# Paged attention: where the transposes of the last period's probabilities stand in TensorE's order

## The chip, the core and the metric

The kernel runs on one core of a Trainium2 chip. The metric is the time of one execution on the device in microseconds (us); lower is better. The kernel before takes 3054.34 us, the median of three runs (3053.44 to 3055.99).

## The reference

The kernel computes one inference step of a two-layer decoder: projections, a short convolution, latent attention over a prompt of 1024 tokens and over a paged cache, a second mixer with convolution and gating, and two feed-forward blocks. The change touches only the paged attention of the eight decoding sequences. Each has 8 new tokens and 8 heads, so 64 query rows, and 64 pages of 128 cached keys. A key has a latent part of 256 numbers, which is the value too, and a rotary part of 32:

```python
def online_update(carry, sc, v):
    m, l, acc = carry
    m_new = jnp.maximum(m, jnp.max(sc, axis=-1))
    alpha = jnp.exp(m - m_new)
    p = jnp.exp(sc - m_new[..., None])
    l_new = l * alpha + jnp.sum(p, axis=-1)
    acc_new = acc * alpha[..., None] + jnp.einsum('bhst,btr->bhsr', p, v.astype(jnp.float32))
    return (m_new, l_new, acc_new)
```

Here `sc` is the product of the queries with the latent part of the keys plus that with the rotary part, scaled, and `v` is the latent part. All of it is in float32.

## The kernel before

`stage_paged` works in 32 periods, h = 0 to 31. A period takes two sequences at once (partitions 0 to 63 and 64 to 127 hold their 64 query rows each) and 1024 keys of each; eight periods finish a pair of sequences. Each engine has its own stream of instructions, in program order, and they meet in semaphores. In a period:

- GpSimd starts the gathers of pages by indirect transfers (line 2691), two of them, and in some periods two more for the rotary parts (line 2697). The pages of a later period are gathered once the scores of a certain earlier one are done (line 3133), so a finished period of scores starts the next gathers.
- VectorE turns the keys in blocks of 32 by 32: `turn` makes two large transposes (line 2701) and two small ones (line 2704) for each half of a period's keys. There are three slots for turned keys. The second half of the next period's keys goes where the scores just finished have read from, so it follows the maximum of the scores directly, and the next scores wait for it (`turned`, `kturned`).
- TensorE makes the scores, `scores(h)` at line 3165: nine score products, eight for 32 numbers each of the latent part and one for the rotary part. Each of the nine has 8 matmul calls on tiles of 32 by 64, and a float32 call counts twice in the trace, so a period has 144 of them (16 for each of the nine). They accumulate in four banks of PSUM, `S_`, which exist once: the scores wait for the exponentials of the period before.
- VectorE takes the maximum (line 3289) and makes the bias (lines 3291, 3293). ScalarE makes the exponentials of the whole period from `S_` into `pr` (line 3252).
- TensorE transposes `pr` in eight pieces of 128 by 128 into PSUM, `turn_p(h)` at line 3177. It waits for the exponentials, and for the copy of the transposes before.
- ScalarE copies them to SBUF, `pt` (line 3243).
- TensorE multiplies them with the pages, `values(h)` at line 3193, 32 in the trace, and VectorE adds the result into the accumulator (lines 3300, 3304).

TensorE runs this one period out of step: after the scores of period h come the values of period h - 1. The maximum and the exponentials of period h run beside these values. TensorE's order is written out by hand in the loop at lines 3207 to 3210. After it, the transposes and values of the last period follow, then the output of the stage, and `stage_tail` goes on with the output projection.

Of the kernel before, what the change touches and what calls it, by code (L numbers as in the profile page):

```python
# [3052 lines left out]
def stage_paged(c, ckv, ctok, qlat, qpe, yb, ring, w_next, first):  # L3053
# [12 lines left out]
    with Stage(nc) as cm:  # L3066
# [39 lines left out]
        def page(g, e):  # L3106

            return units[g // 2 % NSETS][e][:, g % 2 * G4:g % 2 * G4 + G4, :]

        @block.sync  # L3110
        def _(sp):
            def rows(i):
                u, e = i % 2, slice(2 * i, 2 * i + 2)
                if i >= 2:
                    sp.wait_ge(scored, NH_ * (i - 1))
                for a in range(4):
                    load_rows(sp, q9[u], qlat, e, a, q_in[u])
                sp.dma_start(q9[u][:, NCH, :, :], qpe[:, e, :, :].rearrange("p b h t -> p b (h t)")).then_inc(q_in[u], 16)

            rows(1)  # L3120
            rows(2)
            rows(3)
            sp.wait_ge(scored, H)
            sp.dma_start(wkv, c.w_kv_up[0].rearrange("(k p) n -> p k n", p=P)).then_inc(wkv_in, 16)
            sp.wait_ge(valued, 2 * (H - 2) + 2)
            for t in range(2):
                sp.dma_start(ring[0][t][:, :].rearrange("p (k n) -> p k n", k=KD), w_cols(w_next, t * P)).then_inc(w_in[t], 16)
# [21 lines left out]
        @block.tensor  # L3149
        def _(pe):  # L3150
            def scores(h):
                i = h // NH_
                lo, hi = sorted((2 * h % 3, (2 * h + 1) % 3))
                pair = slice(lo, hi + 1, hi - lo)
                pe.wait_ge(q_in[i % 2], 272 * (i // 2) + 272)
                pe.wait_ge(turned, 2 * h + 2)
                pe.wait_ge(kturned, 2 * h + 2)
                if h >= 1:
                    pe.wait_ge(exped, h)
                for n in range(NCH + 1):  # L3160
                    for a in range(4):
                        rows = slice(32 * a, 32 * a + 32)
                        for e in range(2):
                            keys = cT[rows, pair, e, :, 32 * n:32 * n + 32] if n < NCH else kT[rows, pair, e, :, :]
                            ins = pe.matmul(S_[64 * e:64 * e + 64, a, :].rearrange("p (s j i) -> p s j i", s=2, j=G4),
                                            q9[i % 2][rows, n, e, :], keys, start=(n == 0), stop=(n == NCH))
                ins.then_inc(scored, 1)

            def turn_p(h):
                u = h % 2  # L3170
                pe.wait_ge(exped, h + 1)
                if h == 0:
                    pe.wait_ge(own_copied, 1)
                else:
                    pe.wait_ge(pt_set, h)
                for j in range(2 * G4):
                    ins = pe.transpose(PT_[:, j // G4, j % G4 * P:(j % G4 + 1) * P], pr[:, j * P:(j + 1) * P], c.ident)
                ins.then_inc(pt_turned, 1)

            def values(h):  # L3180
                u = h % 2
                pe.wait_ge(pt_set, h + 1)
                if h == H - 1:
                    pe.wait_ge(pt_half, 1)
                if h == 0:
                    pe.wait_ge(own_ready, 1)
                if h >= 2:
                    pe.wait_ge(summed, h - 1)
                for j in range(2 * G4):
                    g = 2 * h + j // G4  # L3190
                    m = P * (j if 2 * h % 3 < (2 * h + 1) % 3 else (j + G4) % (2 * G4))
                    for e in range(2):
                        ins = pe.matmul(O_[u][64 * e:64 * e + 64, :], pt[:, m + 64 * e:m + 64 * e + 64],
                                        page(g, e)[:, j % G4, :], start=(j == 0), stop=(j == 2 * G4 - 1))
                    if j % G4 == G4 - 1:
                        ins.then_inc(valued, 1)

            scores(0)
            for i in range(NPAIR):
                ins = pe.transpose(ownT[:, i * P:(i + 1) * P], own_p[:, i, :], c.ident)  # L3200
            ins.then_inc(own_turned, 1)
            pe.wait_ge(own_copied, 1)
            for i in range(NPAIR):
                ins = pe.matmul(ownO[i], own_pt[:, i, :], ctok[:, :], start=True, stop=True)
            ins.then_inc(own_valued, 1)

            for h in range(1, H):
                turn_p(h - 1)
                scores(h)
                values(h - 1)  # L3210
            def turn_o(pairs, ready):
                pe.wait_ge(o_ready, ready)
                for k in range(2):
                    for i in pairs:
                        ins = pe.transpose(c.ps[:, k, i * P:(i + 1) * P], acc[:, i, k * P:(k + 1) * P], c.ident)
                ins.then_inc(o_turned, 1)

            turn_p(H - 1)
            turn_o(range(NPAIR - 1), 1)
            values(H - 1)  # L3220
            pe.wait_ge(o_copied, 1)
            turn_o((NPAIR - 1,), 2)

            pe.wait_ge(o_copied, 2)
            pe.wait_ge(wkv_in, 16)
            for h in range(NH):
                e = 64 * (h % 2)
                for k in range(2):
                    ins = pe.matmul(c.ps[e:e + 64, 2 + h % 2, (h // 2) * NSA:(h // 2 + 1) * NSA],
                                    wkv[:, k, h * P + NOPE:(h + 1) * P],  # L3230
                                    olat[:, k, h, :, :].rearrange("p b t -> p (b t)"), start=(k == 0), stop=(k == 1))
            ins.then_inc(y_made, 1)
# [1036 lines left out]
```

## Time and profile before

| | us |
|---|---|
| median of three runs | 3054.34 |
| profiled execution | 3060.39 |
| its span, first to last instruction | 3058.60 |
| TensorE busy in the span (matmuls) | 2833.5 |
| VectorE, ScalarE, GpSimd busy | 1741.8, 1080.1, 1214.7 |

The profile is of one execution. PE is TensorE's matmuls and PEld its weight loads, which overlap them; DVE is VectorE, ACT ScalarE, POOL GpSimd. In a row of a timeline stand the start, the time that the group of equal instructions takes, the engine, the line of the kernel, the operation, what is written from what, the shape, the count and, in brackets, how long the engine was idle before it and what released it. "issue" means that the engine waited for nothing that the profile shows.

### The profile page before, as it was taken

The numbers are of one execution on the slowest core, as the hardware profiler recorded it, in microseconds if no ns is written. First come the engines' busy times: TensorE is split into PE (matmuls) and PEld (weight loads), VectorE is DVE, ScalarE is ACT, GpSimd is POOL, SyncE is SP. The second block draws the span as 40 slices with busy tenths as digits, with TensorE's granted clock in tenths as the row PEclk, the third lists the DMA queues.
The fourth block names the chain that finished last, engine by engine and source line by source line (L and its number), as shares of the span: only waits on it lengthen the run. The fifth ranks groups of instructions, "written<-read, shape, count | busy, mean of one in ns | idle before, by whom it ended". The sixth has DMA issues, their size and how long they took to land. (4 is left out here: it accounts for less than half of the span.)

```text
span 3058.6 us, 60317 instructions
## 1 busy us (share of the span) xinstructions
PE 2833.5 (93%) x24873; PEld 2580.9 (84%) x24873; DVE 1741.8 (57%) x3025; ACT 1080.1 (35%) x2174; POOL 1214.7 (40%) x835
## 2 busy tenths in 40 slices
PE   6999899888987989999999997987998999999996
PEld 4888676566666989999999986977998999999996
DVE  5331245566765586666653256888387666664234
ACT  5511026522223553333321034765453333331112
POOL 2411147622223544444433134875544444443202
PEclk8999989999998999999999998999999999999998
DMA  9555300166663322232265232201432232346422
GB/s 313 174 194 191 116 22 1 60 226 229 233 222 94 102 80 100 89 111 99 102 230 186 73 123 76 65 17 31 120 96 85 87 113 88 114 159 214 144 81 81
DMA packets 232380, 377.88 MB, mean 124 GB/s; under 512 B 14506, under 2 KB 155179, under 8 KB 223652
## 3 DMA queue, kind: packets, MB, share of 16 engines
q1 hardware_dynamic: 200092, 253.95, 25.3%
q0 software_dynamic: 11776, 75.50, 6.8%
q10 hardware_dynamic: 20240, 44.57, 4.0%
q8 instruction: 199, 3.26, 0.4%
q14 instruction: 73, 0.60, 0.1%
HBM read 298.71 MB, written 73.28 MB: 122 GB/s over the span
## 5 line engine op out<-in xcount | busy, mean ns | idle before, releaser
L796 PE MATMUL ps<-HS,w_split 128*128 128x272 f32 x1920 | 272.2, 292 | 22.6 <-ACT sg L1053 10.3
L796 PEld LDWEIGHTS ps<-HS,w_split 128*128 128x128 f32 x1920 | 252.9, 190 | 28.3 <-ACT sg L1053 15.0
L812 PE MATMUL ps<-HS,w_ring 128*128 128x272 f32 x1920 | 273.0, 288 | 0.0
L812 PEld LDWEIGHTS ps<-HS,w_ring 128*128 128x128 f32 x1920 | 253.7, 189 | 0.0
L2317 PEld LDWEIGHTS ps<-HS_in,w_split 128*128 128x128 f32 x1728 | 222.6, 191 | 27.7 <-issue 16.4
L2317 PE MATMUL ps<-HS_in,w_split 128*128 128x272 f32 x1728 | 233.4, 294 | 9.2 <-DVE HS_in L2536 9.1
L1791 DVE TENSOR_TENSOR Y<-Y,ps 128x272 f32<-128x272 f32 x256 | 112.2, 438 | 224.6 <-PE ps L812 224.6
L1389 POOL TENSOR_TENSOR w_split<-w_raw,w_split 128x512 fp32r<-128x512 f32 x120 | 170.5, 1433 | 156.0 <-ACT w_split L1045 156.0
L767 PE MATMUL ps<-HS,w_ring 128*128 128x272 f32 x1344 | 179.0, 294 | 22.3 <-PEq L161 12.1
L767 PEld LDWEIGHTS ps<-HS,w_ring 128*128 128x128 f32 x1344 | 174.6, 192 | 24.9 <-POOLq L1438 12.3
L1389 POOL TENSOR_TENSOR w_ring<-w_raw,w_ring 128x512 fp32r<-128x512 f32 x40 | 61.6, 1539 | 269.9 <-ACT w_ring L1045 269.9
L3564 PE MATMUL ps<-HS,w_ring 128*128 128x272 f32 x1032 | 139.5, 298 | 14.6 <-ACT Y L3738 9.0
L3564 PEld LDWEIGHTS ps<-HS,w_ring 128*128 128x128 f32 x1032 | 136.6, 196 | 16.2 <-ACT Y L3738 9.2
L1389 POOL TENSOR_TENSOR hid<-w_raw,hid 128x512 fp32r<-128x512 f32 x80 | 105.2, 1335 | 90.1 <-ACT hid L1045 90.1
L796 PE MATMUL ps<-HS,w_ring 128*128 128x272 f32 x960 | 135.0, 290 | 4.6 <-DVE sg L1657 4.6
L796 PE MATMUL ps<-w_ring,w_split 128*128 128x272 f32 x960 | 135.3, 290 | 0.8 <-DVE sg L1657 0.8
L1385 POOL TENSOR_TENSOR Y<-Y,x_part 128x544 f32<-128x544 f32 x54 | 84.8, 1576 | 129.0 <-DVE Y L1525 107.4
L796 PE MATMUL ps<-HS,hid 128*128 128x272 f32 x960 | 133.4, 288 | 0.5 <-DVE sg L1621 0.5
L796 PEld LDWEIGHTS ps<-HS,w_ring 128*128 128x128 f32 x960 | 127.0, 190 | 5.0 <-DVE sg L1657 5.0
L796 PEld LDWEIGHTS ps<-w_ring,w_split 128*128 128x128 f32 x960 | 127.2, 191 | 1.2 <-DVE sg L1657 1.2
L812 PE MATMUL ps<-HS,w_split 128*128 128x272 f32 x768 | 127.3, 302 | 0.0
L796 PEld LDWEIGHTS ps<-HS,hid 128*128 128x128 f32 x960 | 125.2, 188 | 0.8 <-DVE sg L1621 0.7
(496 smaller groups left out, 6429.0 us busy)
## 6 DMA issues: line engine op xcount, KB each, us to landing
hid_spill<-hid SPq DMA_DIRECT2D x40, 1088.0 KB, 7.3
w_mod_half<-w_mod_in SPq DMA_DIRECT2D x40, 1024.0 KB, 6.2
HS<-hid_spill ACTq DMA_DIRECT2D x32, 1088.0 KB, 11.4
w_raw<-w_ffn_gate_in SPq DMA_DIRECT2D x44, 512.0 KB, 6.4
w_raw<-w_ffn_up_in SPq DMA_DIRECT2D x44, 512.0 KB, 6.1
w_raw<-w_ffn_down_in SPq DMA_DIRECT2D x44, 512.0 KB
x_part<-x_spill SPq DMA_DIRECT2D x54, 272.0 KB, 2.8
x_spill<-Y SPq DMA_DIRECT2D x12, 1088.0 KB, 5.8
```

The lines of the kernel that those rows point to most:

```text
L767: ins = pe.matmul(bank(n), wt[:, a, k, :], HS[:, e, k, qs(q)], start=(k == 0 and j == 0), stop=(k == KD - 1 and j == 2))
L796: ins = pe.matmul(psum(U.banks(u)[b]), part_slot(j, a)[:, k, :], token_part(n, j, e)[:, k, :], start=(j < 3 and k == 0 and i == 0), stop=( ...
L812: ins = pe.matmul(down_bank(n), slots[DOWN_SLOT[t]][:, a, d * P:(d + 1) * P], hid_cols(k, t, q)[:, e, :], start=(t == lo and j == 0), stop ...
L1385: pool.tensor_tensor(y, y, xc[:, 2 * (i % 2):2 * (i % 2) + 2, :], ALU.add).then_inc(x_added[p], 1)
L1389: pool.tensor_tensor(part_slot(j, 1), part_from(j), part_slot(j, 0).bitcast(F32), ALU.subtract).then_inc(part_lo, 1)
L1791: dve.tensor_tensor(Y[:, d, qs(q)], Y[:, d, qs(q)], down_bank(n), ALU.add).then_inc(freed, 1)
L2317: ins = pe.matmul(bank(n), wt[:, a, k, :], HS[:, e, k, qs(q)], start=(k == 0 and j == 0), stop=(k == KD - 1 and j == 2))
L3564: ins = pe.matmul(bank(n)[:, 0:Q], weights(slot(t), a, k), HS[:, e, k, qs(q)], start=(k == 0 and i == 0), stop=(k == KD - 1 and i == 2))
```

## The change

In each pass of the loop for h = 1 to 31, the transposes of the probabilities of period h - 1 no longer precede the scores of period h. They stand within them, behind the fifth and ahead of the sixth of the nine score products.

```diff
@@ -3158,6 +3158,8 @@
                 if h >= 1:
                     pe.wait_ge(exped, h)
                 for n in range(NCH + 1):
+                    if n == 5 and h >= 1:
+                        turn_p(h - 1)
                     for a in range(4):
                         rows = slice(32 * a, 32 * a + 32)
                         for e in range(2):
@@ -3205,7 +3207,6 @@
             ins.then_inc(own_valued, 1)
 
             for h in range(1, H):
-                turn_p(h - 1)
                 scores(h)
                 values(h - 1)
             def turn_o(pairs, ready):
```

## Rows read from the trace of the kernel before

**Rows 1.** The page: busy time and share of the span for each engine.
```profile
PE 2833.5 (93%) x24873; PEld 2580.9 (84%) x24873; DVE 1741.8 (57%) x3025; ACT 1080.1 (35%) x2174; POOL 1214.7 (40%) x835
```

**Rows 2.** By windows: the paged stage, then part of a long period; columns in the first line.
```profile
core 0: us, PE busy (x) PEld busy (x) DVE busy (x) ACT busy (x) POOL busy (x), PEclk, DMA share, GB/s
616.00:945.00 329.00, 298.45 (x5708) 213.89 (x5708) 227.24 (x401) 75.84 (x126) 80.63 (x85) 0.96 0.60 214
...
758.40:763.40 5.00, 2.09 (x42) 1.59 (x50) 0.00 (x0) 0.00 (x0) 0.00 (x0) 0.81 0.08 25
```

**Rows 3.** Waits of 614 to 945: total us, times, longest us.
```profile
DVE run L3289 <- PE ps L3165: 100.7, 32, 8.6
...
ACT ckv L3243 <- PE ps L3177: 73.8, 31, 3.3
...
PE ps L3165 <- issue: 27.2, 20, 3.4
...
PEld ps L3177 <- ACT ckv L3252: 4.6, 12, 0.4
```

**Rows 4.** The instructions of line 3289: duration in ns, first and last start.
```profile
L3289 DVE TENSOR_REDUCE run<-ps x32: 1224/1225/1226, 614.1 to 942.2; 128x1 f32<-128x1024 f32 x32
```

**Rows 5.** Timeline of TensorE's weight loads, 734.7 to 745 and on.
```profile
734.80 0.86 PEld L3177 LDWEIGHTS ps<-cst,ckv 128*128 128x128 f32 x8 [0.39 <-ACT ckv L3252]
...
735.82 0.79 PEld L3165 LDWEIGHTS ps<-k_all 32*64 32x64 f32 x30 [0.17 <-issue]
...
737.19 3.21 PEld L3165 LDWEIGHTS ps<-k_all 32*64 32x64 f32 x114 [0.57 <-issue]
740.78 3.22 PEld L3193 LDWEIGHTS ps<-q_all,ckv 128*64 128x64 f32 x32 [0.39 <-issue]
744.38 0.75 PEld L3177 LDWEIGHTS ps<-cst,ckv 128*128 128x128 f32 x7 [0.39 <-issue]
...
745.41 3.70 PEld L3165 LDWEIGHTS ps<-k_all 32*64 32x64 f32 x144 [0.17 <-issue]
```

**Rows 6.** Timeline of VectorE, 731 to 742.
```profile
731.33 1.23 DVE L3289 TENSOR_REDUCE run<-ps 128x1 f32<-128x1024 f32 x1 [3.40 <-PE ps L3165]
...
735.13 0.46 DVE L2704 STREAM_TRANSPOSE k_all<-pages_kpe 128x128 f32<-128x128 f32 x2
...
740.89 1.22 DVE L3289 TENSOR_REDUCE run<-ps 128x1 f32<-128x1024 f32 x1 [2.13 <-PE ps L3165]
```

**Rows 7.** Timelines of VectorE (749 to 766), GpSimd and ScalarE (731 to 755).
```profile
749.66 1.23 DVE L3289 TENSOR_REDUCE run<-ps 128x1 f32<-128x1024 f32 x1 [1.34 <-PE ps L3165]
764.92 1.23 DVE L3289 TENSOR_REDUCE run<-ps 128x1 f32<-128x1024 f32 x1 [7.47 <-PE ps L3165]
...
731.56 0.95 POOL L2691 DMA_INDIRECT pages_ckv<-cache_ckv_in,ckv_rows  x1 [8.62 <-PE ps L3165]
...
735.32 0.96 POOL L2697 DMA_INDIRECT pages_kpe<-cache_kpe_in,kpe_rows  x1 [0.30 <-PE ps L3193]
...
737.22 1.03 ACT L3243 ACTIVATE ckv<-ps 128x1024 f32<-128x1024 f32 x1 [2.85 <-PE ps L3177]
...
745.52 1.03 ACT L3243 ACTIVATE ckv<-ps 128x1024 f32<-128x1024 f32 x1 [1.60 <-PE ps L3177]
```

**Rows 8.** Timeline of TensorE's matmuls, single stretches of 734 to 770.
```profile
735.86 0.48 PE L3165 MATMUL ps<-k_all 32*64 32x256 f32 x8
...
744.39 1.09 PE L3177 MATMUL ps<-cst,ckv 128*128 128x128 f32 x8
745.42 4.14 PE L3165 MATMUL ps<-k_all 32*64 32x256 f32 x144
...
750.89 3.24 PE L3193 MATMUL ps<-q_all,ckv 128*64 128x256 f32 x27 [0.54 <-issue]
...
755.09 2.83 PE L3165 MATMUL ps<-k_all 32*64 32x256 f32 x92
761.31 3.57 PE L3165 MATMUL ps<-k_all 32*64 32x256 f32 x52 [3.39 <-issue]
```

**Rows 9.** Transfers of 758 to 760: share in 40 slices, and the queues.
```profile
DMA  6995896694261222090000000000000000000500
...
q0 software_dynamic: 76, 0.23, 29.3%
q8 instruction: 1, 0.02, 3.2%
```

## The prediction, made before the change was run

> **What bounds the kernel now.** Start with the page: TensorE is busy 93% of the span and no other engine passes 57% [rows 1], so a change of order counts only where TensorE stands still or is made to. The change lies in the paged stage, and the view by windows gives that stage 329.0 us with TensorE busy for 298.5, the DMA engines 60% busy and a mean granted clock of 0.96 [rows 2]. Next come the waits of this stage: what VectorE and ScalarE wait for is TensorE, and TensorE itself is idle mostly with "issue" as the only releaser, 27.2 us in 20 pauses within the score products, and for the exponentials in 12 short ones, 4.6 us together [rows 3]. The 32 maximum reductions mark the periods: 31 gaps in 328.1 us, a mean of 10.58 us [rows 4]. The timelines of single periods say what fills them.
>
> A quiet period runs from the reduction at 740.89 to that at 749.66, 8.77 us [rows 6, 7]: values, transposes, scores. Its scores take 4.14 us [rows 8], its values 3.60 us from first load to the transposes (740.78 to 744.38), and from the first load of the transposes to the first load of the scores there are 1.03 us (744.38 to 745.41) [rows 5].
>
> What starts the scores is the point of the whole case. They wait for the keys that VectorE turns, two large transposes and two small ones right behind the maximum. In the period at 731.33 the last small one ends at 735.59 (735.13 + 0.46), 4.26 us after the reduction began, and the scores' first load is at 735.82 and first product at 735.86, 0.26 us later [rows 5, 6, 8]. I read the same 0.26 us in 21 of the 31 periods. So the keys, and not TensorE's transposes, set the start there; the transposes fill a hole of TensorE that is there anyway: values end around 734.8, keys are ready at 735.6.
>
> The long periods have another cause. The scores that begin at 755.09 stop after 92 of 144 products and go on at 761.31 after 3.39 us without work [rows 8], and the period takes 15.26 us (749.66 to 764.92) [rows 6, 7]. In the window from 758 to 760 the gathers' traffic dies down, and one packet of 0.02 MB of an instruction queue comes through [rows 9]. The gathers are started by the end of the preceding scores. I take it that the next block of TensorE's instructions stands behind the gathered pages, and call it a fetch pause. Twelve periods hold one of 1.4 us or more within the scores (25.3 us together; this is the longest), all after product 89, so behind the place where five of the nine (80 of 144) are through. Values have small ones (0.54 us at 750.89) [rows 8].
>
> **The change, part by part.** The transposes leave the place ahead of the scores and come behind the fifth product. No instruction is added or removed, on no engine and on no queue; 31 groups of eight transposes move, one in each of the 31 gaps.
>
> (a) *What it removes.* The 1.03 us ahead of the scores. In 21 periods that buys nothing: the scores still wait for the keys, to the same instant. In the rest the values end late, and the gain is up to 1.0 us.
>
> (b) *What it adds.* The transposes now stand in a stream that has no hole: 0.86 us of loads, plus the idle time of the load side when a full-array tile follows the others, 0.39 us, plus 0.17 us back [rows 5]: 1.42 us. Bounds: 1.03 us (if the turnover into them is free) and 1.6 us (the turnover into values, 0.39 us, counted once more in part).
>
> (c) *The waits that move.* All their conditions (exponentials of the period before, the copy before that) are fulfilled by the time scores may start at all, since the scores wait for the same exponentials. Behind the waiting transposes only the last four products are queued. The wait costs 0. The values wait for ScalarE's copy of 1.03 us [rows 7]. It had all the scores to hide in; now it has four ninths of 4.14 us, 1.84 us. Started 0.04 us behind the transposes' end (745.52 against 744.39 + 1.09) [rows 7, 8] it is done 0.8 us before the scores are. Cost 0; were the cover gone, 1.03 us a period.
>
> (d) *A hold that may go.* In periods where GpSimd issues four gathers, not two, the copy comes at 737.22 although the transposes' last load ends at 735.66 (734.80 + 0.86), and the load side stands idle for 0.57 us after 30 of the scores' loads [rows 5, 7]. The period is 9.56 us instead of 8.77 [rows 6], 0.8 us more. In each such period the release is 5.9 us behind the reduction, some 0.94 us behind the end of GpSimd's last issue (735.32 + 0.96 = 736.28) [rows 7]. What is held seems to be the signal of the transposes. After the change that signal comes near 4.5 + 2.3 + 1.1 = 7.9 us, past the hold: 0.8 us gained. The other end is that TensorE itself is held: 0 gained. I take 0.8, since 30 score products passed in the meantime.
>
> The sum, by the four kinds of period:
> - seven quiet ones (8.77 us, one 9.01): 7 x 1.42 = +9.9
> - seven with the hold (9.56 to 9.61 us): 7 x (1.42 - 0.8) = +4.3
> - five with late values and no fetch pause (9.6 to 10.5 us): 5 x 1.42, less 4.2 for the earlier start and 0.5 of the hold = +2.4
> - twelve with a fetch pause of at least 1.4 us in the scores: 0. The instructions come when the gathers let them (the packet comes 8.3 us or more after the reduction, 758 less 749.66, and the scores go on at 11.65) [rows 7, 8, 9], and that instant is tied to the preceding scores' end. The transposes are ahead of the pause in both kernels and eat into it. Bounds 0 and 12 x 1.42 - 4.7 = +12.3.
>
> That is +16.6. Against it the clock: within this stage the mean is 0.96 [rows 2], so at most 0.04 x 329 = 13 us go to half clock (1.2 for 2.4 GHz), and the rows show the low level beside long pauses: 0.81 over 758.4 to 763.4 [rows 2]. Pauses that shrink by 1.4 us should spare one stretch; I take 1.6 us. Sum: +15 us, in the stage and so in the whole, as the stage's end is on TensorE's path and the next stage's products wait for it.
>
> The profiled execution took 3060.39 us, a span of 3058.60 and 1.79 around it; the median of the three timed runs is 3054.34, 6 us (0.2%) lower. I put the difference on the median: 3054.3 + 15 = 3069.
>
> The Trainium skill (Runtime: NRT & Kernel Launch, section Instruction fetch mechanics) says that instructions come in 16 KiB blocks of 256 and that crossing a block's boundary is mostly hidden. The packet size in the trace agrees; the hiding does not, with 3.39 us in one place. If it held in the changed kernel, no pause would be there to take the transposes in, and every period would pay: that is the first rival.
>
> **The rivals.**
> *Every period pays.* The pauses wait for so many instructions to be run, so that they move along with the delay; then the twelve pay 12.3 us and, if the hold stays too, 7 x 0.8 = 5.6 and 0.5 more. 16.6 + 12.3 + 6.1 = +35: 3089. For it: blocks are asked for by position. Against: the pauses end when the gathers do.
> *Hidden after all.* Transposes cost only 1.03 us (-0.39 x 19 = -7), the pauses in values vanish and with them three half-clock stretches (-5): 16.6 - 7 - 5 = +4.6, about 3058. For it: 20 pauses, half of them small. Against: the 0.26 us in 21 periods.
> *Faster.* Place: the fetch pauses. Between asking for a block and needing it TensorE now has 1.42 us more work in scores plus a wait of 0.8 us for the keys. If the block's arrival is fixed by the asking and not by the gathers, pauses shrink by 2.2 us: the twelve (25.3 us of pause together) pay 12.3 and gain up to 25.3, net -13, and the half clock that follows them goes, -12. 16.6 - 13 - 12 = -8: 3046. It decides once a pause shrinks by more than about 2 us. Against it: in the trace the packet itself starts only as the gathers fade.
> *Not what it says.* The order is in TensorE's own stream, so it must show; no chance given.
>
> **How the numbers follow.** Forecast (+8 to +24 us) 0.55, every period pays 0.19, hidden 0.20, faster 0.06. What a measurement of this kernel can tell is about 0.2%, 6.1 us: slower by more has 0.55 + 0.19 = 0.74, within it 0.20, faster 0.06. Range for 8 in 10: 3056 (a little below the hidden case) to 3087 (nearly the whole of the first rival).
>
> **What would show it.** Quiet periods at 10.2 us instead of 8.77, the first score product still 4.5 us behind the reduction, an idle time of some 0.8 us of TensorE ahead of it with VectorE's key transposes as releaser, and no hold in the periods with four gathers. Periods with a long fetch pause as long as before, their pauses some 1.4 us shorter. Copies right behind the transposes, values not waiting for them. The prediction is wrong if the scores start earlier in quiet periods, if the pauses keep their length, or if the values wait for the copy.

## The result, and the profile after

The changed kernel takes 3064.2 us, median of 13 runs (3057.2 to 3067.5), against 3054.7 for the kernel before (3050.5 to 3061.3); the ratio is 1.0025, with a 95% interval of 1.0017 to 1.0033. That is 5 to 10 us slower. The forecast was slower, by 15 us, within 3056 to 3087. The profiled execution took 3067.46 us with a span of 3065.7, 7.1 us above that of before.

Between the first and the last maximum reduction there are now 339.4 us instead of 328.1 [rows 4], so the paged stage alone lost 11.3 us:

```profile
L3290 DVE TENSOR_REDUCE run<-ps x32: 1224/1225/1226, 612.5 to 951.9; 128x1 f32<-128x1024 f32 x32
```

(Line numbers behind the transposes are one or two higher than before.) The remaining -4 us lie outside: the first reduction comes 1.7 us earlier, and from the last one to the end it is 2113.8 instead of 2116.4 us, in code that is the same. One profile of each cannot tell that from chance. The same holds for every single period below.

The waits of the stage, in total us, times and longest:

```profile
ACT ckv L3244 <- PE ps L3179: 163.0, 31, 6.1
...
PE ps L3167 <- DVE k_all L2704: 28.0, 28, 1.3
...
PE ps L3167 <- issue: 14.2, 15, 2.5
```

The middle row is new. TensorE's score products wait for VectorE's turned keys in 28 of 31 periods, 1.0 us each. And the last row has shrunk from 27.2 us in 20 pauses [rows 3] to 14.2 in 15. A quiet period on TensorE (start, duration, and in brackets the idle time and its releaser):

```profile
747.04 3.67 PE L3195 MATMUL ps<-q_all,ckv 128*64 128x256 f32 x32
751.75 2.42 PE L3167 MATMUL ps<-k_all 32*64 32x256 f32 x80 [1.03 <-DVE k_all L2704]
754.10 1.09 PE L3179 MATMUL ps<-cst,ckv 128*128 128x128 f32 x8
755.12 1.98 PE L3167 MATMUL ps<-k_all 32*64 32x256 f32 x64
757.03 3.86 PE L3195 MATMUL ps<-q_all,ckv 128*64 128x256 f32 x32
```

and on VectorE in the same stretch:

```profile
747.22 1.23 DVE L3290 TENSOR_REDUCE run<-ps 128x1 f32<-128x1024 f32 x1 [3.04 <-PE ps L3167]
...
751.03 0.46 DVE L2704 STREAM_TRANSPOSE k_all<-pages_kpe 128x128 f32<-128x128 f32 x2
...
757.21 1.22 DVE L3290 TENSOR_REDUCE run<-ps 128x1 f32<-128x1024 f32 x1 [2.56 <-PE ps L3167]
```

The values end at 750.71, TensorE stands for 1.03 us until the keys are there (751.49, plus 0.26), and the scores start 4.53 us behind the reduction, as before. The transposes come on top inside the scores. The period is 9.99 us instead of 8.77 [rows 6, 7].

By the four kinds of period of the prediction, summed over the gaps between reductions in the two traces:

| kind, periods | before | after | measured | predicted |
|---|---|---|---|---|
| quiet, 7 | 61.6 | 70.0 | +8.3 | +9.9 |
| with the hold, 7 | 67.0 | 74.8 | +7.8 | +4.3 |
| late values, 5 | 50.1 | 52.1 | +2.0 | +2.4 |
| long fetch pause, 12 | 149.3 | 142.6 | -6.7 | 0, and -1.6 for the clock |

The clock of the stage: the mean granted clock over 614 to 955 is 0.99, over 616 to 945 it was 0.96 [rows 2]. Of seven short stretches at the lower level (1.2 GHz) within the 31 periods, two are left.

```profile
core 0: us, PE busy (x) PEld busy (x) DVE busy (x) ACT busy (x) POOL busy (x), PEclk, DMA share, GB/s
614.00:955.00 341.00, 297.61 (x5712) 204.65 (x5710) 227.01 (x402) 76.13 (x127) 80.69 (x85) 0.99 0.58 207
```

### The profile page after: what moved, and what is told of

It is laid out like the page before. It is cut to its first block and busy times, and to the rows that moved or that the text cites. A ratio compares the mean times of both kernels' runs of the same rounds, so it can differ in the third digit from the quotient of the medians.

```text
span 3065.7 us, 60317 instructions
## 1 busy us (share of the span) xinstructions
PE 2828.7 (92%) x24873; PEld 2568.6 (84%) x24873; DVE 1730.5 (56%) x3025; ACT 1077.8 (35%) x2174; POOL 1218.0 (40%) x835
## 6 DMA issues: line engine op xcount, KB each, us to landing
HS<-hid_spill ACTq DMA_DIRECT2D x32, 1088.0 KB, 11.3
```

## The experiments

Theory: the change costs the hole that TensorE keeps ahead of the scores, because the keys start them, and nothing else; and where an instruction block comes late, the delay is absorbed. Rivals: the break in the stream of score products or the short cover for the copy is what costs; the long periods are long for another reason. Every kernel ran beside the kernel before; each ratio is against that.

### The keys earlier, in both kernels

```diff
@@ def turn(g)
-                for e in range(2):
+                for e in range(1 if g % 2 == 1 and g >= 7 else 2):
                     ins = first.turn_pages(dve, g, e, page(g, e))
```

> The kernel before, with one large key transpose of VectorE left out in each odd group from the seventh on (29 of the 31 periods; old keys are used there, so part of the scores is not computed from the right pages). The keys are ready 1.15 us earlier, 3.1 us behind the reduction. Theory (in the kernel before, the transposes fill a hole that the keys would leave; values, transposes and exponentials would start the scores at nearly the same time): quiet periods stay at 8.75 us or so, time within 2 us of the kernel before. Rival (the keys alone set the start): quiet periods fall by up to 0.8 us, time 10 to 20 us lower.

> The changed kernel with the same transposes left out. Theory (the changed kernel loses because the scores wait for the keys with nothing to fill the hole): first score product at about 3.7 us behind the reduction instead of 4.53, quiet periods 9.15 instead of 9.99, and the time 8 to 16 us below the changed kernel, so close to the kernel before (0 to +6 us). Rival (it loses because the transposes break the stream of score products, whatever starts them): the time stays at that of the changed kernel, +8 or so against before.

Measured: the kernel before with fewer keys 3038.1 us (0.9952, 0.9940 to 0.9965), the changed one 3042.5 us (0.9959, 0.9946 to 0.9972). The two are now 4 us apart by the medians, 2 us by the ratios, instead of 8 by the ratio. The two intervals overlap, so a loss of nothing is not excluded. The profile of the changed one is of its slowest execution (3058.73 us); its periods are read here, not its total. In the changed one the first score product comes 3.43 to 3.54 us behind the reduction in most periods, and the quiet period is 8.88 us (747.11 to 755.99), not 9.99:

```profile
747.11 1.23 DVE L3290 TENSOR_REDUCE run<-ps 128x1 f32<-128x1024 f32 x1 [3.48 <-PE ps L3167]
755.99 1.22 DVE L3290 TENSOR_REDUCE run<-ps 128x1 f32<-128x1024 f32 x1 [2.06 <-PE ps L3167]
```

In the kernel before, quiet periods stay at 8.70 to 8.77 us, as the theory has it: there the transposes stand where the hole would be. So the loss of a quiet period falls from 1.22 us to about 0.2.

In periods with four gathers the loss stays. They take 10.5 us in the changed kernel with fewer keys, as in the changed one, and 9.5 to 9.6 in the other. The scores start a microsecond earlier there, but the first 80 products then take 4.0 us instead of 2.9, with a stop in them:

```profile
740.07 2.13 PE L3167 MATMUL ps<-k_all 32*64 32x256 f32 x37
742.48 1.58 PE L3167 MATMUL ps<-k_all 32*64 32x256 f32 x43 [0.27 <-issue]
```

So in these periods earlier keys buy nothing: the hold of the prediction comes in their place.

Both times lie below what was expected: the first 15 us below the kernel before, where within 2 was expected, the second 11 to 13 below it, where 0 to +6 was expected. So the time of the first is the one that the rival gave, while its quiet periods are those of the theory. In the profile of the first the stage is 12.9 us shorter. There the pauses take 20.2 us in 21 instead of 27.2 in 20, and the mean clock is 0.99. Blocks of instructions arrive earlier: the first long pause ends 9.7 us behind its reduction, not 10.8. Why fewer VectorE transposes hasten that is open.

### The pages in two lots, in both kernels

```diff
@@ gpsimd
                 for e in range(2):
+                    if e == 1 and h >= 3:
+                        pool.wait_ge(kturned, 2 * h - 2)
                     first.gather_pages(pool, c, units[h % NSETS][e], h, e, p_in[h % NSETS])
```

> The kernel before, with GpSimd's second gather of a period held back until the next keys' first half is turned (about 4.3 us behind the reduction instead of 1.5), so that the gathers come in two lots. Theory (TensorE's instruction blocks stand behind the gathered pages): pauses in scores fall from 25 us in twelve to under 10, the time goes down by 10 to 30 us. Rival (pauses come from how fast blocks are used up): pauses and time as before, within 3 us. If GpSimd's issuing itself holds TensorE at the start of scores, all periods may show the hold of 0.8 us, up to +18 us.

> The changed kernel with the same two lots. Theory (the cost of the change is 1.2 us in every period, and was hidden in the long fetch pauses of the kernel before): without pauses nothing hides it, so it stands 20 to 35 us above the other kernel with two lots. Rival (long periods pay nothing for another reason): it stands 8 to 12 us above it, as the changed kernel does above the kernel before.

Measured: 3039.9 us (0.9960, 0.9946 to 0.9974) and 3087.9 us (1.0117, 1.0096 to 1.0138), 48 us apart. The pauses of "issue" in the scores fall from 27.2 us to 3.6 and 1.4 (first: the kernel before's order with two lots; second: the changed order):

```profile
PE ps L3167 <- issue: 3.6, 9, 1.0
```

```profile
PE ps L3169 <- DVE k_all L2704: 30.2, 29, 1.1
PE ps L3169 <- issue: 1.4, 5, 0.4
```

So the pauses depend on when the gathers are issued, and with the pauses gone the change costs five to six times as much. The spans differ by 42.0 us; 31 periods at 1.26 would be 39. Reductions of the two, first the old order, then the changed one:

```profile
717.93 1.23 DVE L3291 TENSOR_REDUCE run<-ps 128x1 f32<-128x1024 f32 x1 [3.83 <-PE ps L3167]
727.04 1.23 DVE L3291 TENSOR_REDUCE run<-ps 128x1 f32<-128x1024 f32 x1 [1.68 <-PE ps L3167]
738.31 1.22 DVE L3291 TENSOR_REDUCE run<-ps 128x1 f32<-128x1024 f32 x1 [3.83 <-PE ps L3167]
```

```profile
719.08 1.23 DVE L3292 TENSOR_REDUCE run<-ps 128x1 f32<-128x1024 f32 x1 [2.92 <-PE ps L3169]
731.60 1.23 DVE L3292 TENSOR_REDUCE run<-ps 128x1 f32<-128x1024 f32 x1 [5.09 <-PE ps L3169]
741.90 1.23 DVE L3292 TENSOR_REDUCE run<-ps 128x1 f32<-128x1024 f32 x1 [2.86 <-PE ps L3169]
```

Periods with two gathers take 9.11 and 10.30 us, those with four 11.27 and 12.52. The expected 20 to 35 us for the pair was too low: all 31 periods pay, and about as much as the quiet periods of the plain pair. The four-gather periods show the price of the new order of gathers: with the rotary issues of GpSimd now beside the scores until 8.0 us behind the reduction, the period takes 2.2 us longer than one with two gathers.

### The rotary gathers between the two lots, in both kernels

```diff
@@ gpsimd
-                for e in range(2):
-                    first.gather_pages(pool, c, units[h % NSETS][e], h, e, p_in[h % NSETS])
+                first.gather_pages(pool, c, units[h % NSETS][0], h, 0, p_in[h % NSETS])
                 if h % 2 == 0:
...
+                if h >= 3:
+                    pool.wait_ge(kturned, 2 * h - 2)
+                first.gather_pages(pool, c, units[h % NSETS][1], h, 1, p_in[h % NSETS])
```

> The kernel before, with the pages in two lots and the two gathers of rotary parts issued between them, so that at the start of the scores at most one issue of GpSimd is left. Theory (a large pause comes from the instruction block behind the gathered pages, and the hold from GpSimd issuing rotary gathers beside the scores): periods with four gathers fall from 11.2 us with two lots, and from 9.6 us and more in the kernel before, to 9.1, like those with two; the stage takes some 290 us instead of 328, and the time is 30 to 45 us below the kernel before. Rival (the slow scores of the kernel with two lots come from the pages' transfers running beside them, not from the rotary issues): periods stay near 11 us, the time 10 to 15 us below.

> The changed kernel with the same order of gathers. Theory (no pauses are left to take the transposes in): every one of the 31 periods pays 1.2 us, 35 to 42 us above the other kernel with this order, so near the kernel before, -5 to +8. Rival (the cost was tied to the holds or to the two lots): 10 to 20 us above it.

Measured: 3018.5 us (0.9888, 0.9868 to 0.9908) and 3050.9 us (0.9987, 0.9977 to 0.9998), 32 us apart, a little under the 35 to 42 expected; the spans differ by 31.3. The first is 36 us below the kernel before and the best of this study. Its stage:

```profile
L3291 DVE TENSOR_REDUCE run<-ps x32: 1223/1225/1226, 615.3 to 905.8; 128x1 f32<-128x1024 f32 x32
```

290.5 us instead of 328.1. Its periods with two gathers take 9.07 us, those with four 9.27 at the least (719.01 to 728.28) and mostly up to 9.6; in the changed order, 10.30 and 10.51 (728.64 to 739.15):

```profile
719.01 1.23 DVE L3291 TENSOR_REDUCE run<-ps 128x1 f32<-128x1024 f32 x1 [1.62 <-PE ps L3167]
728.28 1.23 DVE L3291 TENSOR_REDUCE run<-ps 128x1 f32<-128x1024 f32 x1 [1.84 <-PE ps L3167]
737.35 1.22 DVE L3291 TENSOR_REDUCE run<-ps 128x1 f32<-128x1024 f32 x1 [1.63 <-PE ps L3167]
```

```profile
728.64 1.23 DVE L3292 TENSOR_REDUCE run<-ps 128x1 f32<-128x1024 f32 x1 [2.86 <-PE ps L3169]
739.15 1.23 DVE L3292 TENSOR_REDUCE run<-ps 128x1 f32<-128x1024 f32 x1 [3.08 <-PE ps L3169]
```

With hardly a pause (2.9 us) and no long hold, the change costs 1.2 us in a period, and 1.06 us in the mean of the 31 gaps (323.2 us less 290.5), since a few periods of the first still have a pause. That is the second confirmation of what the absorption was worth: 30 to 32 us less 8.

### Other places for the transposes

```diff
-                    if n == 5 and h >= 1:
+                    if n == 1 and h >= 1:
                         turn_p(h - 1)
```

> The transposes behind the first instead of the fifth score product. Theory (the hole at the keys' wait is lost wherever in the scores the transposes stand): quiet periods 9.99 us as in the changed kernel, the time within 4 us of it, +4 to +12 against before. Rival (the cost comes from the short cover that is left for the copy): 5 us or more below the changed kernel.

Measured: 3060.3 us (1.0023, 1.0010 to 1.0035). Quiet periods are 9.99 us, as at the fifth. The copy then has nearly all the scores to hide in, and nothing is gained, so the short cover was no part of the cost. One thing is better: periods with four gathers are 9.99 us too. The transposes, at 5.2 to 6.2 us behind the reduction, stand where the score products are held otherwise, and suffer nothing.

The next kernel has the transposes behind the ninth product (the lines taken out are those of the changed kernel):

```diff
                 for n in range(NCH + 1):
-                    if n == 5 and h >= 1:
-                        turn_p(h - 1)
...
                 ins.then_inc(scored, 1)
+                if h >= 1:
+                    turn_p(h - 1)
```

> The transposes behind the ninth score product, ahead of the values. Nothing breaks the scores, but the values wait for ScalarE's copy. Theory: the scores start at 4.53 us or later, the values end at 0.3 + 1.0 + 1.1 + 0.2 + 3.6 = 6.2 us behind the reduction, so that values and no longer keys start the next scores, quiet periods 10.2 to 10.4 us, the time +10 to +20 against before. Rival (it is the break in the stream that costs, and the copy is hidden): quiet periods 9 us, the time as before.

Measured: 3043.8 us (0.9973, 0.9962 to 0.9983). The sign of the expectation was wrong: this is 11 us faster than the kernel before by the medians, 8 by the ratio. The mechanism per period was right: values wait 1.11 us for the copy, and the values start the scores 5.63 us behind the reduction:

```profile
744.91 3.67 PE L3195 MATMUL ps<-q_all,ckv 128*64 128x256 f32 x32 [1.11 <-ACT ckv L3244]
748.52 4.14 PE L3165 MATMUL ps<-k_all 32*64 32x256 f32 x144
752.59 1.09 PE L3179 MATMUL ps<-cst,ckv 128*128 128x128 f32 x8
754.79 3.67 PE L3195 MATMUL ps<-pages_ckv,ckv 128*64 128x256 f32 x32 [1.11 <-ACT ckv L3244]
```

The quiet period is 9.88 us, below the 10.2 expected. But nearly all periods are quiet: the scores begin behind GpSimd's last issue (4.95 us), so there is no hold, and only four pauses in scores are left, 5.6 us together. I had applied my own theory to one side only: a longer period takes in pauses here too. 23 of the 31 gaps lie between 9.88 and 10.02 us, against a mean of 10.58 before. That the longer period is the whole reason is not shown: the kernels with the transposes behind the fifth and the first product have quiet periods of 9.99 us and keep 14.2 and some 13 us of pauses.

This kernel also tells what the pauses are tied to. The first long pause, in it and in the kernel before:

```profile
633.18 3.23 PE L3165 MATMUL ps<-k_all,q_rows 32*64 32x256 f32 x98
638.79 2.86 PE L3165 MATMUL ps<-k_all,q_rows 32*64 32x256 f32 x46 [2.39 <-issue]
```

```profile
638.23 2.83 PE L3165 MATMUL ps<-k_all,q_rows 32*64 32x256 f32 x90
643.30 1.95 PE L3165 MATMUL ps<-k_all,q_rows 32*64 32x256 f32 x54 [2.24 <-issue]
```

It stands behind 90 products in the kernel before and behind 98 here, where the eight transposes no longer precede them; the other three pauses are eight products later too (134, 136 and 126 for 126, 128 and 118). In the changed kernel, where the transposes precede them, nine of them stand at the very products of the kernel before. Counting all records of TensorE in the trace (weight loads, products and the sequencer's), the long pauses of these three kernels are a multiple of 256 apart, without exception (768, 1024, 1536 and so on). And the queue of the packet in [rows 9] moves 199 packets of 16 KiB in the execution, for 50939 records of TensorE, or 256 each. So a pause waits for a fixed place in TensorE's instructions, and the instruction block is no longer only a guess.

### What holds the scores, and what makes the pauses

Three orders of gathers with TensorE's order of before. First both rotary gathers, then both of pages:

```diff
+                if h % 2 == 0:
...
+                        first.gather_kpe(pool, c, pk[v % 2][e], v, e, k_in[v % 2])
                 for e in range(2):
                     first.gather_pages(pool, c, units[h % NSETS][e], h, e, p_in[h % NSETS])
-                if h % 2 == 0:
...
-                        first.gather_kpe(pool, c, pk[v % 2][e], v, e, k_in[v % 2])
```

> The kernel before, with the two gathers of rotary parts issued ahead of the two of pages, all four as soon as the scores are done. The last issue still ends 4.95 us behind the reduction, but it is one of pages. Theory (what holds TensorE at the start of scores is a rotary issue beside them): the hold of 0.8 us shrinks to the 0.3 us that a page issue cost in the kernel with two lots, quiet periods with four gathers 9.1 us, 0 to -8 us against before. Rival (any issue at that time holds, by its place): they stay at 9.56 us and the time as before.

Measured: 3053.3 us (1.0008, 0.9998 to 1.0017), no difference. The hold stays: the copy comes 5.92 us behind the reduction of 729.32, 0.95 us behind the end of the last issue, although that is one of pages now:

```profile
733.34 0.95 POOL L2691 DMA_INDIRECT pages_ckv<-cache_ckv_in,ckv_rows  x1 [0.30 <-PE ps L3193]
...
729.32 1.22 DVE L3289 TENSOR_REDUCE run<-ps 128x1 f32<-128x1024 f32 x1 [3.37 <-PE ps L3165]
738.91 1.22 DVE L3289 TENSOR_REDUCE run<-ps 128x1 f32<-128x1024 f32 x1 [2.16 <-PE ps L3165]
...
735.24 1.02 ACT L3243 ACTIVATE ckv<-ps 128x1024 f32<-128x1024 f32 x1 [2.89 <-PE ps L3177]
```

So it goes with the fourth issue in a row, of whatever kind (the rival). Whether its number or its time counts is not told apart: where four issues follow each other without a wait, the last ends at 4.95 us.

The other two have the rotary gathers between the two of pages, once with no wait, once with this one:

```diff
+                if h >= 3:
+                    pool.wait_ge(exped, h - 2)
                 first.gather_pages(pool, c, units[h % NSETS][1], h, 1, p_in[h % NSETS])
```

> The kernel before, with the rotary gathers between the two of pages, none held back. Theory (fetch pauses need both lots of pages ahead of the instruction block): in periods with four gathers the lots are 3.8 us apart and the pauses are small there, while periods with two gathers keep theirs, -8 to -18 us against before. Rival (holding back, not order, made the gain of 36 us): -3 to +3.

> The same order, with the second gather of pages held until the exponentials are done (3.0 us behind the reduction), so that its issue ends at 4.0 us, ahead of the scores, in periods with two gathers, and at 4.95 with four. Theory (distance between the lots takes the pauses away, a page issue beside the scores costs 0.3 us): periods with two gathers at 8.77 to 8.9 us instead of 9.07, those with four as in the kernel with the rotary gathers between held-back lots, 9.3 us, the time 36 to 45 us below the kernel before. Rival (1.5 us between the lots are too little): pauses of 1 us and more come back in six or more periods, 15 to 30 us below it.

Measured: 3040.0 us (0.9961, 0.9946 to 0.9975) with no wait, within the expectation, and 3042.6 us (0.9971, 0.9956 to 0.9986) with it, short of even the rival's 15 us. With no wait, some pauses in periods with four gathers shrink (0.46 us where it was 1.62, none where it was 1.68), others stay (1.88 us for 1.90), and most of those with two gathers keep 2.2 us. With the wait, the second issue ends at 4.2 us, quiet periods with two gathers are indeed 8.77 us, but their pauses remain, 19.5 us in 19 over the stage:

```profile
PE ps L3167 <- issue: 19.5, 19, 2.6
```

A second issue that ends at 4.2 us does little for the pauses of these periods, one that ends at 5.5 takes them away. Where between the two it turns was not tried.

The packets fit. In the kernel before, each of the twelve long pauses ends 2.2 to 2.8 us behind the start of a packet of 16 KiB, and that packet starts 7.5 to 9.2 us behind the reduction. In the kernel before with two lots, the packets for the same places in TensorE's instructions start at 6.2 us at the latest.

## Why the prediction was right

**What starts the scores.** Right, and it carried the sign. Keys are ready 4.27 us behind the reduction in both kernels, the scores start at 4.53; removing the 1.03 us ahead of them bought nothing. The pair with fewer keys is the test: once the keys are early, the start moves to 3.43 us, the quiet periods lose about 0.2 us instead of 1.22, and the whole loss shrinks to 2 to 4 us. The idle time ahead of the scores is 1.03 us, where the prediction expected some 0.8. Its 0.26 us "in 21 of the 31 periods" stand in 19; in two more the first product comes 0.35 and 0.53 us behind the keys. No term of the sum hangs on that.

**What the move adds (b).** 1.42 us by the prediction, 1.22 us measured (9.99 less 8.77), between the bounds. The prediction had added the two turnovers in full. Part of them may lie beside the running products; that was not looked into.

**The waits (c).** Right. The copy starts 0.04 us after the transposes (755.23 against 754.10 + 1.09) and ends ahead of the values in every kernel but the one with the transposes behind the ninth product. The first-product kernel shows that more cover gives nothing.

**The hold (d).** Wrong term. Predicted: the whole 0.8 us gained, since only the transposes' signal seemed to be held. Measured: periods with four gathers take 10.49 us against 9.99, so 0.5 us stays and 0.3 is gained; in the sum of the seven, +7.8 instead of +4.3 (one of the seven grew a pause too, 11.58 us). The score products themselves are slow there: the first 80 take 2.90 us (741.27) against 2.42 (751.75).

```profile
741.27 2.90 PE L3167 MATMUL ps<-k_all 32*64 32x256 f32 x80 [0.98 <-DVE k_all L2704]
```

**The fetch pauses.** Right in kind: the pause ends when the gathers let it, and the delay eats into it. The period that held the longest pause has, in the changed kernel:

```profile
761.74 2.92 PE L3167 MATMUL ps<-k_all 32*64 32x256 f32 x80 [0.85 <-DVE k_all L2704]
764.59 1.09 PE L3179 MATMUL ps<-cst,ckv 128*128 128x128 f32 x8
765.61 0.67 PE L3167 MATMUL ps<-k_all 32*64 32x256 f32 x12
767.48 1.94 PE L3167 MATMUL ps<-k_all 32*64 32x256 f32 x52 [1.20 <-issue]
```

Again the pause comes behind 92 products. Nine of the twelve periods still hold one of more than 0.6 us, and in these nine it ends 10.6 us behind the reduction on the average in both kernels. Over the twelve, the pauses fall from 25.3 to 12.9 us, 1.0 us each, where the prediction said some 1.4; two became longer. The twelve periods did not stay equal but fell by 6.7 us, more than 0 and the clock's 1.6 us, and single ones moved by anything from -3.0 to +1.6 us. That their sum came so near to equal is in part luck. With pauses shorter, five of the seven half-clock stretches went, where I had counted one. A half-clock stretch of 3.4 us is worth up to 1.7 us, so these alone could give the 6.7 us; that they do is not shown. The runs with two lots show the other side, 48 and 32 us, where nothing is absorbed. The rival in which every period pays (+35) therefore has about the size of the loss in a kernel without pauses, though not for its reason. What the Trainium skill says (Runtime: NRT & Kernel Launch, section Instruction fetch mechanics), that crossing a block is mostly hidden, fits the kernels with two lots and not this one, with 27 us of pauses.

**The sum.** +15 predicted; +11.3 in the stage, +7.1 in the span, 7.6 by the ratio. Three terms were off: the quiet periods came out 1.6 us lower, the hold 3.5 higher, the twelve long periods with the clock 5 lower. These errors partly cancel, and that the time fell inside the range owes something to that. (The rival "hidden after all" adds up to 3058.9, not 3058.)

## What to carry to other kernels

An operation ahead of a wait for something else is free until it is moved; before moving it, look at what ends the wait right behind it, and by how little. A loss or gain per period has to be carried through the other stalls: here a change worth 1.2 us a period cost 8 us, and 32 to 48 us in kernels whose stalls had been removed. So take away the shared stall first and judge orders afterwards; the stall was the larger prize (36 us), won by holding back one gather of pages on GpSimd and putting the rotary ones ahead of it, with TensorE's order as before.

## What the runs showed of the hardware

- TensorE's instructions come in blocks of 256 of its records, one 16 KiB packet each (199 packets, 50939 records), and a block can come late behind gathered data: in the kernel before, the packets of twelve blocks start 7.5 to 9.2 us behind the reduction and work resumes at 9.8 to 11.7 us. Such pauses take 27.2 us in one stage, and 2.9 us (five pauses) when the gathers come in two lots with the rotary ones between.
- TensorE's small score products go slower where GpSimd issues a gather beside them: 0.3 us for one page issue (9.07 against 8.77), 0.5 to 0.8 us for a fourth issue in a row, 2.2 us more for two rotary issues in the middle of the scores (11.27 against 9.11). Full-size transposes in the same place lost nothing (9.99 us with four gathers as with two). Which resource they share was not found.
- With one large transpose fewer on VectorE per period, pauses of instruction fetch shrink from 27.2 to 20.2 us (one profile of each), and the time by 15 us (10 and 25 executions). Not explained.
